# Recurrence of a streaming encoder step: state scaling and gate on ScalarE, decays straight from the running sum, a later spread of v

## Chip, core and metric

One core of one Trainium2 chip. The time is device microseconds of one execution of the whole program; the figure for a kernel is the median of its runs. Engines: PE is TensorE (matmuls), DVE is VectorE, ACT is ScalarE, POOL is GpSimd, SP is SyncE, which issues the DMAs.

## What is computed

One step of an encoder trunk with two layers over 640 tokens: a new stream of 512 tokens ("prompt") and eight running streams of 16 tokens each ("samples"). Layer 0 is an RWKV-7 time mix with a SwiGLU, layer 1 a forgetting attention with a SwiGLU. The change lies in the time mix. Its core, for each of 16 heads of 64 channels, is this recurrence over tokens:

```
w_log = -softplus(-(w0 + tanh(xw @ w1) @ w2)) - 0.5
decay = exp(-exp(w_log))
kk    = normalised(k * k_k)
k     = k * (1 + (a - 1) * k_a)
step:   sa = S @ a_t                      (a_t = -kk, b_t = kk * a)
        S  = S * decay + sa b_t^T + v_t k_t^T
        y  = S @ r_t
```

Outputs are y of both inputs, the last states S, the shifts, and keys, values and log forget values of layer 1.

## The kernel before, in words

The kernel computes the recurrence in chunks instead of token by token. Channels are cut into NF = 8 tiles of 128 (two heads each). For each tile the 640 tokens are five blocks of 128: four prompt blocks in order (NPT = 4) and one that holds the eight samples. Within a block everything is matrices: a triangular system between the tokens is inverted by doubling blocks ("inv", "off", "add"), and between blocks only the state of 64x64 per head is carried (`state_p` for the prompt, `state_s` for the samples).

The order of work is written out by hand. Every engine runs the same loop over **rounds** i = 0 to 7 and a last round, and within a round over 20 **slots** k (`PHASES`, `STEPS`). In one round four tiles are in work at once: tile i + 1 is prepared (`act_prepare`, `pool_prepare`, `dve_prepare`: sigmoids, norms, running sums, decays, scaled keys; from slot 14 its Gram matrices), tile i is inverted (`pe_merge`, `act_blocks`, `dve_merge`), tile i - 1 carries its state (`pe_states`, `act_states`, `dve_states`), and tile i - 2 is normalised and put out. Slots 0, 3, 6, 9, ... are "off" (products L1485 on PE, masked into `off` by DVE L2036), slots 1, 4, 7, 10, ... "add" (L1500 on PE, added into `inv_t` by DVE L2050), slots 2, 5, 8, ... "inv" (ACT packs `inv_f` L1740, PE transposes L1462, ACT copies `inv_n` L1747). An engine executes its instructions in the order of the program; between engines semaphores order them.

The state of tile i - 1 goes through the blocks n = 0 to 3 as "pre", "u" and "out" in slots 3(n+1), 3(n+1)+1 and 3(n+1)+2:
- pre: PE multiplies the state and adds the part of v (L1523, L1525); DVE copies the result to `u_pre` (L2059) and scales the state by the block's decay into `state_d` (L2064). PE's "pre" of block n waits until the new state of block n - 1 is there.
- u: PE applies the inverse (L1531), ACT copies to `u_tok` (L1767).
- out: PE forms y and the new addition to the state (L1536 to L1544); DVE puts decay times addition plus `state_d` into `state_p` (L2071, once per head); ACT copies y (L1770).

The samples have their own steps s_from, s_pre, s_u, s_out and s_state in slots 4, 6, 7, 9 and 11. s_state needs two spread copies: `spread[:, 0]` of u by DVE (L2090, slot 8) and `spread[:, 1]` of v by POOL (L1811, slot 6).

The preparation of tile f = i + 1 that matters here:
- slot 4: ACT loads the table for Ln and Exp and computes the root of the key norm (L1717, L1722).
- slot 5: POOL normalises `kk` (L1843); DVE sums the log decays by a scan into `c_sum` (L1995).
- slot 6: DVE centres the sum into `c_mid` (L1999, a copy of the sample part L2001).
- slot 7: POOL forms `tmp_q` = kk times gate (L1848), turns the gate into the factor of k (L1850) and multiplies k (L1851). DVE takes the logarithms of 12 block decays from the sums (L2006: three of the prompt, L2007: the last one, L2008: eight of the samples) and subtracts the token's own (L2009).
- slot 8: ACT takes four Exps (L1791 to L1794), the last of them over the 12 decays. POOL multiplies r and k of tile i (L1826), DVE normalises the output of tile i - 2 (L1951).
- slots 9 and 10: POOL scales k (L1858), DVE scales tmp_q (L2016).

`act_states` runs ahead of `act_prepare` in a slot, and both come after `act_blocks` of that slot. After the recurrence come the output projection, the first SwiGLU, the projections and attention of layer 1 and the second SwiGLU, all in the same program.

Of the kernel before, what the change touches and what calls it, by code (L numbers as in the profile page):

```python
# [3 lines left out]
P = 128  # L4
# [98 lines left out]
def build(nc, src, dst):  # L103
# [339 lines left out]
    def tile_of(f):  # L443
        return 0 <= f < NF
# [1315 lines left out]

    def act_states(act, f, k):
        for step, n in STEPS[k]:
            if step == "u":
                bank = filled(act, ("u", f, n))
                if n:
                    filled(act, ("y", f, n - 1))
                read(act.activation(u_tok[:, :, :], ps[:, bank, 0:P].rearrange("p (h i) -> p h i", h=2), ACT.Copy), ("u", f, n))  # L1767
            elif step == "out":
                bank = filled(act, ("y", f, n))
                read(act.activation(k_t[:, f, n * P:(n + 1) * P], ps[:, bank, 0:P], ACT.Copy), ("y", f, n))  # L1770
            elif step == "s_from":
                bank = filled(act, ("s_from", f))
                if f:
                    filled(act, ("s_out", f - 1))
                read(act.activation(s_from[:, :, :].rearrange("p q (s t) -> p q s t", s=NS),
                                    ps[:, bank, 0:2 * NS * TS].rearrange("p (s q t) -> p q s t", s=NS, q=2), ACT.Copy), ("s_from", f))
            elif step == "s_u":
                bank = filled(act, ("s_u", f))
                if f:
                    act.wait_ge(S("spread_made"), f)  # L1780
                read(act.activation(su_tok[:, :, :], ps[:, bank, 0:P].rearrange("p (h i) -> p h i", h=2), ACT.Copy), ("s_u", f))
            elif step == "s_out":
                bank = filled(act, ("s_out", f))
                read(act.activation(k_t[:, f, TP:T], ps[:, bank, 0:P], ACT.Copy), ("s_out", f))

    def act_prepare(act, f, k, chain):
        if k == 8:

            act.wait_ge(S("sums_made"), f + 1)
            filled(act, ("ss", f))  # L1790
            act.activation(e_neg[:, :], c_mid[:, :], ACT.Exp, scale=GAMMA)  # L1791
            act.activation(c_mid[:, :], c_mid[:, :], ACT.Exp, scale=-GAMMA)
            act.activation(c_sum[:, :], c_sum[:, :], ACT.Exp, scale=-GAMMA)
            act.activation(decays[:, f % 3, :], decays[:, f % 3, :], ACT.Exp, scale=-GAMMA).then_inc(S("decays_made"), 1)  # L1794

    def pool_rec(pool, i, chain):
        for k in range(SLOTS):
            if tile_of(i + 1) and k == 0:
                pool_squares(pool, i + 1)
            if tile_of(i - 1) and k == 0:  # L1800
                if i - 1:
                    pool.wait_ge(S("state_p_stored"), 32 * (i - 1))
                pool.memset(state_p[:, :, :], 0.0).then_inc(S("state_zeroed"), 1)
            if tile_of(i - 1) and k == 6:

                f = i - 1
                if f:
                    filled(pool, ("s_state", f - 1, 1))
                if f >= 2:
                    filled(pool, ("sv_t", f - 2))  # L1810
                pool.tensor_tensor(spread[:, 1, :, :, :],  # L1811
                                   v_tok[:, SAMPLE, f * P:(f + 1) * P].rearrange("p (h i) -> p h i", h=2).unsqueeze(2)
                                   .broadcast_to([P, 2, NS // 2, HD]),
                                   stream_of_row(), MUL).then_inc(S("v_spread_made"), 1)
            if tile_of(i + 1):
                pool_prepare(pool, i + 1, k, chain)
            if tile_of(i - 1) and k == 13:
                f = i - 1
                for g in range(2):
                    emptied(pool, ("s_state", f, g))  # L1820
                pool.tensor_tensor(state_s[:, :, :], state_s[:, :, :], decays[:, f % 3, NPT:].unsqueeze(2).broadcast_to([P, NS, HD]), MUL) \
                    .then_inc(S("state_s_made"), 1)
            if tile_of(i) and k == 8:

                pool.wait_ge(S("k_decayed"), i + 1)
                pool.tensor_tensor(k_t[:, i, :], r_t[:, i, :], k_t[:, i, :], MUL).then_inc(S("rk_made"), 1)  # L1826
# [13 lines left out]
    def pool_prepare(pool, f, k, chain):  # L1840
# [3 lines left out]
        elif k == 7:  # L1844

            pool.wait_ge(S("kk_normed"), f + 1)
            pool.wait_ge(S("gate_a_made"), f + 1)
            pool.tensor_tensor(tmp_q[:, :], kk[:, :], gate_a[:, :], MUL).then_inc(S("kk_a_made"), 1)  # L1848
            pool.wait_ge(S("kk_a_made"), f + 1)
            chain(pool.tensor_scalar(gate_a[:, :], gate_a[:, :], col("k_a", f), one_minus_ka[:, f:f + 1], MUL, ADD))  # L1850
            pool.tensor_tensor(k_t[:, f, :], k_t[:, f, :], gate_a[:, :], MUL).then_inc(S("k_made"), 1)  # L1851
        elif k == 9:

            pool.wait_ge(S("k_made"), f + 1)
            pool.wait_ge(S("decays_made"), f + 1)
            if f:
                filled(pool, ("bk_tok", f - 1, 2))
            pool.tensor_tensor(bk[:, 1, :], k_t[:, f, :], e_neg[:, :], MUL).then_inc(S("k_decayed"), 1)  # L1858
        elif k in (12, 15):
            n, at = (NPT - 2, slice(0, TP - P)) if k == 12 else (NPT - 1, slice(TP - P, T))  # L1860
            if f >= 2:
                filled(pool, ("y", f - 2, n))
            pool.tensor_tensor(ra[:, f % 2, R_OF, at], r_t[:, f, at], c_mid[:, at], MUL).then_inc(S("r_made"), 1)
# [124 lines left out]
    def dve_prepare(dve, f, k, chain):  # L1988
# [13 lines left out]
        elif k == 7:  # L2002

            d = decays[:, f % 3, :]
            chain.wait()
            dve.tensor_tensor(d[:, 0:NPT - 1], c_mid[:, P - 1:TP - P:P], c_sum[:, P + HD - 1:TP:P], ADD)  # L2006
            dve.tensor_copy(d[:, NPT - 1:NPT], c_mid[:, TP - 1:TP])  # L2007
            chain(dve.tensor_copy(d[:, NPT:], c_mid[:, TP + TS - 1:T:TS]))  # L2008
            dve.tensor_tensor(c_sum[:, :], c_mid[:, :], sig_w[:, :], SUB).then_inc(S("sums_made"), 1)  # L2009
        elif k == 10:  # L2010

# [41 lines left out]
    def dve_states(dve, f, k, chain):  # L2053
        for step, n in STEPS[k]:
            if step == "pre":
# [1 line left out]
                if n:  # L2057
                    filled(dve, ("u", f, n - 1))
                read(dve.tensor_copy(u_pre[:, :, :], ps[:, bank, 0:P].rearrange("p (h i) -> p h i", h=2)), ("pre", f, n))  # L2059
                if n == 0:  # L2060
                    dve.wait_ge(S("state_zeroed"), f + 1)
                else:
                    emptied(dve, ("state", f, n - 1))
                chain.mark(dve.tensor_scalar(state_d[:, :, :], state_p[:, :, :], decays[:, f % 3, n:n + 1], None, MUL))  # L2064
            elif step == "out":
                bank = filled(dve, ("state", f, n))
                chain.wait()
                filled(dve, ("y", f, n))
                for hh in range(2):
                    rows = slice(hh * HD, (hh + 1) * HD)  # L2070
# [653 lines left out]
```

## Time and profile before

| | |
|---|---|
| median of 3 runs | 2049.6 us (2043.78 to 2049.98) |
| profiled execution | 2049.81 us, span in the trace 2048.0 us |
| mean granted clock of TensorE | 0.976 of full speed |
| PE busy | 1944.3 us, 95% of the span |
| DVE busy | 1014.3 us, 50% |
| ACT busy | 760.5 us, 37% |
| POOL busy | 160.2 us, 8% |
| chain that ended last | PE 86%, DVE 8%, issue 3%, ACT 2% |

The span runs from the first to the last instruction that the profiler recorded; the execution's own time has some 2 us around it. Busy is the time in which an engine had an instruction in work. The chain is the sequence of work that ended last, followed back from the last instruction to what released each. A granted clock of 1.00 is 2.4 GHz, 0.50 is 1.2 GHz; a mean between them is a stretch with part of each. An instruction's length in the timeline contains time in which it had started and could not go on. A row of a stretch gives its bounds and length, then the busy time (and number) of PE, PEld (TensorE's weight loads), DVE, ACT and POOL, the mean granted clock, the DMA share and GB/s. Rounds are named by i; in the trace round 2 runs from 347.15 to 397.34 us.

### The profile page before, as it was taken

The numbers are of one execution on the slowest core, as the hardware profiler recorded it, in microseconds if no ns is written. First come the engines' busy times: TensorE is split into PE (matmuls) and PEld (weight loads), VectorE is DVE, ScalarE is ACT, GpSimd is POOL, SyncE is SP. The second block draws the span as 40 slices with busy tenths as digits, with TensorE's granted clock in tenths as the row PEclk, the third lists the DMA queues.
The fourth block names the chain that finished last, engine by engine and source line by source line (L and its number), as shares of the span: only waits on it lengthen the run. The fifth ranks groups of instructions, "written<-read, shape, count | busy, mean of one in ns | idle before, by whom it ended". The sixth has DMA issues, their size and how long they took to land.

```text
span 2048.0 us, 37266 instructions
## 1 busy us (share of the span) xinstructions
PE 1944.3 (95%) x15616; PEld 1842.8 (90%) x15616; DVE 1014.3 (50%) x1820; ACT 760.5 (37%) x1332; POOL 160.2 (8%) x167
## 2 busy tenths in 40 slices
PE   4999898999999899999999999999999999999996
PEld 4999777778877899999999999997689999999996
DVE  7845356777764467332233245175856533223334
ACT  5845254545544134221122233135854422112221
POOL 0000232323230000000000000002300000000000
PEclk9999989989999999999999999999999999999998
DMA  4111000000002222112221122336621221221111
GB/s 176 63 62 50 11 1 15 16 15 15 14 14 68 85 83 81 64 68 78 83 83 56 64 88 83 124 118 247 221 83 63 83 83 53 74 101 62 67 65 65
DMA packets 30325, 150.70 MB, mean 74 GB/s; under 512 B 4784, under 2 KB 7600, under 8 KB 17872
## 3 DMA queue, kind: packets, MB, share of 16 engines
q1 hardware_dynamic: 30160, 148.32, 20.7%
q8 instruction: 126, 2.06, 0.4%
q14 instruction: 39, 0.32, 0.0%
HBM read 137.84 MB, written 10.47 MB: 72 GB/s over the span
## 4 chain that ended last, share of the span: by engine, by line
PE 86%; DVE 8%; issue 3%; ACT 2%; DMA 0%; SPq 0%; DVEq 0%; POOL 0%; ACTq 0%; POOLq 0%
PE ps L682 20%; PE ps L684 20%; PE ps L683 20%; PE ps L1500 3%; PE ps L774 2%; PE ps L775 2%; PE ps L776 2%; PE ps L1485 1%; DVE gram L1984 1%; PE ps L2183 1%; PE ps L1462 1%; PE ps L1381 1%; PE ps L2203 1%; PE ps L1418 1%; PE ps L1531 1%
## 5 line engine op out<-in xcount | busy, mean ns | idle before, releaser
L682 PE MATMUL ps<-x_hi,w_hi 128*128 128x320 f32 x2192 | 680.7, 311 | 24.0 <-DVE x_lo L832 14.9
L684 PE MATMUL ps<-x_hi,w_lo 128*128 128x320 f32 x2192 | 678.0, 309 | 0.0
L683 PE MATMUL ps<-x_lo,w_hi 128*128 128x320 f32 x2064 | 638.0, 309 | 0.0
L677 DVE TENSOR_TENSOR w_lo<-raw,w_hi 128x2048 fp32r<-128x2048 f32 (+3 forms) x109 | 227.3, 2085 | 485.4 <-ACT w_hi L670 485.4
L682 PEld LDWEIGHTS ps<-x_hi,w_hi 128*128 128x128 f32 x2192 | 413.0, 188 | 27.7 <-issue 22.3
L684 PEld LDWEIGHTS ps<-x_hi,w_lo 128*128 128x128 f32 x2192 | 413.2, 188 | 0.0
L683 PEld LDWEIGHTS ps<-x_lo,w_hi 128*128 128x128 f32 x2064 | 388.8, 188 | 0.2
L670 ACT ACTIVATE w_hi<-raw 128x2048 fp32r<-128x2048 f32 (+3 forms) x109 | 190.0, 1744 | 493.4 <-PE ps L684 493.3
L682 PE MATMUL ps<-hid_hi,w_hi 128*128 128x320 f32 x704 | 217.4, 309 | 0.0
L683 PE MATMUL ps<-hid_lo,w_hi 128*128 128x320 f32 x704 | 217.4, 309 | 0.0
L684 PE MATMUL ps<-hid_hi,w_lo 128*128 128x320 f32 x704 | 217.4, 309 | 0.0
L682 PEld LDWEIGHTS ps<-hid_hi,w_hi 128*128 128x128 f32 x704 | 132.4, 188 | 0.0
L683 PEld LDWEIGHTS ps<-hid_lo,w_hi 128*128 128x128 f32 x704 | 132.4, 188 | 0.0
L684 PEld LDWEIGHTS ps<-hid_hi,w_lo 128*128 128x128 f32 x704 | 132.4, 188 | 0.0
L1011 ACT ACTIVATE hid_hi<-gate_h 128x320 fp32r<-128x320 f32 x88 | 41.5, 471 | 208.0 <-DVE gate_h L1064 200.5
L1098 DVE TENSOR_TENSOR h<-h,ps 128x320 f32<-128x320 f32 x96 | 45.5, 485 | 113.3 <-PE ps L684 113.2
L1064 DVE TENSOR_TENSOR gate_h<-ps,gate_e 128x320 f32<-128x320 f32 x80 | 39.3, 491 | 123.4 <-PE ps L684 89.3
L774 PE MATMUL ps<-w_hi,x_hi 128*128 128x256 f32 x320 | 90.6, 283 | 1.0 <-DVE x_lo L832 1.0
L775 PE MATMUL ps<-w_lo,x_hi 128*128 128x256 f32 x320 | 90.4, 283 | 0.0
L776 PE MATMUL ps<-w_hi,x_lo 128*128 128x256 f32 x320 | 90.1, 282 | 0.0
L1984 DVE TENSOR_TENSOR gram<-ps,table 128x512 f32<-128x512 f32 x80 | 51.5, 686 | 42.5 <-PE ps L1424 42.5
L1500 PEld LDWEIGHTS ps<-off,inv_n 64*128 64x128 f32 x864 | 57.0, 202 | 13.7 <-issue 12.4
(265 smaller groups left out, 2811.7 us busy)
## 6 DMA issues: line engine op xcount, KB each, us to landing
raw<-in_w_gate SPq DMA_DIRECT2D x22, 1024.0 KB, 4.8
raw<-in_w_up SPq DMA_DIRECT2D x22, 1024.0 KB, 4.8
raw<-in_w_down SPq DMA_DIRECT2D x16, 768.0 KB, 4.4
raw<-in_w_down SPq DMA_DIRECT2D x16, 640.0 KB, 3.9
raw<-in_w_kv SPq DMA_DIRECT2D x8, 1024.0 KB, 4.9
past_k<-in_past_k SPq DMA_DIRECT2D x8, 1024.0 KB, 7.2
past_v<-in_past_v SPq DMA_DIRECT2D x8, 1024.0 KB, 4.9
raw<-in_w_r SPq DMA_DIRECT2D x4, 1024.0 KB, 6.8
```

The costliest lines, as they stand in the source:

```text
L670: act.activation(w_hi[:, slot, 0:n], raw[:, slot, 0:n], ACT.Copy).then_inc(S("w_hi_made"), 1)
L677: dve.tensor_tensor(w_lo[:, slot, 0:n], raw[:, slot, 0:n], w_hi[:, slot, 0:n].bitcast(F32), SUB) \
L682: pe.matmul(out, w, x, start=start, stop=False)
L683: pe.matmul(out, w, xl, start=False, stop=False)
L684: return pe.matmul(out, wl, x, start=False, stop=stop)
L774: pe.matmul(out, xh, hi[:, k, :], start=k == 0, stop=False)
L775: pe.matmul(out, xh, lo[:, k, :], start=False, stop=False)
L776: return pe.matmul(out, xl, hi[:, k, :], start=False, stop=k == NF - 1)
L1011: act.activation(hid_hi[:, 2 * pair + p // 2, t0:t0 + HALF], gate_h[:, p % 2, :], ACT.Copy, scale=0.5) \
L1098: read(dve.tensor_tensor(h[:, m, t0:t0 + HALF], h[:, m, t0:t0 + HALF], ps[:, bank, 0:HALF], ADD), key)
L1500: mm = pe.matmul(ps[:, bank, (u - u0) * HD:(u - u0 + 1) * HD], inv_n[rows, u, :] if n else tab("even")[rows], off[rows, n % 2, u, :], star ...
L1984: read(dve.tensor_tensor(gram[:, f % 2, hh, slot(u), :, :].rearrange("p (k q) t -> p k q t", k=2), ps[:, bank, :].rearrange("p (k q t) -> ...
```

## The change

Four edits in the recurrence:
- `state_d` is computed by ACT in the new step "pre" of `act_states` (slots 3, 6, 9, 12) by a Copy with a scale per partition, with a semaphore `state_scaled` that DVE's "out" waits for; the scaling L2064 on DVE goes.
- In slot 7 ACT computes the factor of k in `act_prepare` (Identity with scale and bias), after a wait for `kk_a_made`, and signals `gate_k_made`; POOL waits for that, and its L1850 goes.
- The two copies L2007 and L2008 on DVE go. ACT takes the Exp of these nine decays straight from `c_mid` and of the other three in place, ahead of the Exp that overwrites `c_mid`, and waits for its own reads (`decays_read`); `decays_made` is signalled by the Exp of `c_sum`, which is now the last.
- POOL's spread of v (L1811) stands in slot 9 instead of slot 6, for the same tile.

```diff
@@ -1760,7 +1760,15 @@
 
     def act_states(act, f, k):
         for step, n in STEPS[k]:
-            if step == "u":
+            if step == "pre":
+                if n == 0:
+                    act.wait_ge(S("state_zeroed"), f + 1)
+                    if f:
+                        emptied(act, ("state", f - 1, NPT - 1))
+                else:
+                    emptied(act, ("state", f, n - 1))
+                act.activation(state_d[:, :, :], state_p[:, :, :], ACT.Copy, scale=decays[:, f % 3, n:n + 1]).then_inc(S("state_scaled"), 1)
+            elif step == "u":
                 bank = filled(act, ("u", f, n))
                 if n:
                     filled(act, ("y", f, n - 1))
@@ -1784,14 +1792,22 @@
                 read(act.activation(k_t[:, f, TP:T], ps[:, bank, 0:P], ACT.Copy), ("s_out", f))
 
     def act_prepare(act, f, k, chain):
+        if k == 7:
+
+            act.wait_ge(S("kk_a_made"), f + 1)
+            act.activation(gate_a[:, :], gate_a[:, :], ACT.Identity, scale=col("k_a", f), bias=one_minus_ka[:, f:f + 1]) \
+               .then_inc(S("gate_k_made"), 1)
         if k == 8:
 
             act.wait_ge(S("sums_made"), f + 1)
             filled(act, ("ss", f))
             act.activation(e_neg[:, :], c_mid[:, :], ACT.Exp, scale=GAMMA)
+            act.activation(decays[:, f % 3, NPT - 1:NPT], c_mid[:, TP - 1:TP], ACT.Exp, scale=-GAMMA)
+            act.activation(decays[:, f % 3, NPT:], c_mid[:, TP + TS - 1:T:TS], ACT.Exp, scale=-GAMMA)
+            act.activation(decays[:, f % 3, 0:NPT - 1], decays[:, f % 3, 0:NPT - 1], ACT.Exp, scale=-GAMMA).then_inc(S("decays_read"), 1)
+            act.wait_ge(S("decays_read"), f + 1)
             act.activation(c_mid[:, :], c_mid[:, :], ACT.Exp, scale=-GAMMA)
-            act.activation(c_sum[:, :], c_sum[:, :], ACT.Exp, scale=-GAMMA)
-            act.activation(decays[:, f % 3, :], decays[:, f % 3, :], ACT.Exp, scale=-GAMMA).then_inc(S("decays_made"), 1)
+            act.activation(c_sum[:, :], c_sum[:, :], ACT.Exp, scale=-GAMMA).then_inc(S("decays_made"), 1)
 
     def pool_rec(pool, i, chain):
         for k in range(SLOTS):
@@ -1801,7 +1817,7 @@
                 if i - 1:
                     pool.wait_ge(S("state_p_stored"), 32 * (i - 1))
                 pool.memset(state_p[:, :, :], 0.0).then_inc(S("state_zeroed"), 1)
-            if tile_of(i - 1) and k == 6:
+            if tile_of(i - 1) and k == 9:
 
                 f = i - 1
                 if f:
@@ -1846,8 +1862,7 @@
             pool.wait_ge(S("kk_normed"), f + 1)
             pool.wait_ge(S("gate_a_made"), f + 1)
             pool.tensor_tensor(tmp_q[:, :], kk[:, :], gate_a[:, :], MUL).then_inc(S("kk_a_made"), 1)
-            pool.wait_ge(S("kk_a_made"), f + 1)
-            chain(pool.tensor_scalar(gate_a[:, :], gate_a[:, :], col("k_a", f), one_minus_ka[:, f:f + 1], MUL, ADD))
+            pool.wait_ge(S("gate_k_made"), f + 1)
             pool.tensor_tensor(k_t[:, f, :], k_t[:, f, :], gate_a[:, :], MUL).then_inc(S("k_made"), 1)
         elif k == 9:
 
@@ -2003,9 +2018,7 @@
 
             d = decays[:, f % 3, :]
             chain.wait()
-            dve.tensor_tensor(d[:, 0:NPT - 1], c_mid[:, P - 1:TP - P:P], c_sum[:, P + HD - 1:TP:P], ADD)
-            dve.tensor_copy(d[:, NPT - 1:NPT], c_mid[:, TP - 1:TP])
-            chain(dve.tensor_copy(d[:, NPT:], c_mid[:, TP + TS - 1:T:TS]))
+            chain(dve.tensor_tensor(d[:, 0:NPT - 1], c_mid[:, P - 1:TP - P:P], c_sum[:, P + HD - 1:TP:P], ADD))
             dve.tensor_tensor(c_sum[:, :], c_mid[:, :], sig_w[:, :], SUB).then_inc(S("sums_made"), 1)
         elif k == 10:
 
@@ -2057,14 +2070,9 @@
                 if n:
                     filled(dve, ("u", f, n - 1))
                 read(dve.tensor_copy(u_pre[:, :, :], ps[:, bank, 0:P].rearrange("p (h i) -> p h i", h=2)), ("pre", f, n))
-                if n == 0:
-                    dve.wait_ge(S("state_zeroed"), f + 1)
-                else:
-                    emptied(dve, ("state", f, n - 1))
-                chain.mark(dve.tensor_scalar(state_d[:, :, :], state_p[:, :, :], decays[:, f % 3, n:n + 1], None, MUL))
             elif step == "out":
                 bank = filled(dve, ("state", f, n))
-                chain.wait()
+                dve.wait_ge(S("state_scaled"), NPT * f + n + 1)
                 filled(dve, ("y", f, n))
                 for hh in range(2):
                     rows = slice(hh * HD, (hh + 1) * HD)

```

## Rows read from the trace of the kernel before

**Rows 1.** Waits of TensorE, 284 to 705 us: who for whom, total us, times, longest

```profile
PE ps L1523 <- DVE state_p L2071: 6.1, 4, 1.5
PE ps L1500 <- DVE off L2036: 3.8, 6, 0.7
```

**Rows 2.** Busy time by stretch: rounds 2, 3, 4, part of 6; columns as told above

```profile
347.15:397.34 50.19, 46.17 (x558) 39.44 (x556) 38.31 (x93) 26.38 (x59) 15.35 (x12) 1.00 0.05 16
397.34:453.69 56.35, 52.39 (x557) 44.85 (x555) 38.49 (x93) 26.60 (x59) 15.36 (x12) 0.88 0.05 14
453.69:505.39 51.70, 49.26 (x557) 42.01 (x555) 37.45 (x93) 26.27 (x59) 15.38 (x12) 0.93 0.05 15
580.00:588.00 8.00, 8.00 (x47) 7.76 (x47) 3.29 (x8) 1.67 (x6) 1.37 (x1) 0.50 0.00 0
```

**Rows 3.** Timeline of round 2, TensorE: start, length, engine, line, operation, idle before

```profile
357.25 0.42 PE L1541 MATMUL ps<-u_tok,bk_tok 128*128 128x128 f32 x2
...
361.57 1.33 PE L1500 MATMUL ps<-off,inv_n 64*128 64x64 f32 x20 [0.66 <-DVE off L2036]
...
368.33 0.49 PE L1523 MATMUL ps<-state_p,ra 128*128 128x128 f32 x2 [1.54 <-DVE state_p L2071]
...
370.38 1.33 PE L1500 MATMUL ps<-off,inv_n 64*128 64x64 f32 x20
```

**Rows 4.** Timeline of round 2, VectorE

```profile
358.81 2.12 DVE L1995 TENSOR_TENSOR_SCAN c_sum<-table,sig_w 128x640 f32<-128x640 f32 x1
360.96 0.55 DVE L2036 TENSOR_TENSOR off<-ps,merge_tab 128x192 f32<-128x192 f32 x2
...
361.63 0.71 DVE L2064 TENSOR_SCALAR state_d<-state_p,decays 128x128 f32<-128x128 f32 x1
...
362.47 0.70 DVE L1999 TENSOR_TENSOR c_mid<-c_sum 128x512 f32<-128x512 f32 x1
...
364.67 0.74 DVE L2006 TENSOR_TENSOR decays<-c_mid,c_sum 128x3 f32<-128x3 f32 x1
...
365.40 1.52 DVE L2008 COPY decays<-c_mid 128x8 f32<-128x8 f32 x1
...
367.70 0.57 DVE L2071 SCALAR_TENSOR_TENSOR state_p<-ps,decays,state_d 64x64 f32<-64x64 f32 x2
...
368.91 0.82 DVE L1951 TENSOR_TENSOR k_t<-k_t,stats 128x640 f32<-128x640 f32 x1
369.76 0.56 DVE L2036 TENSOR_TENSOR off<-ps,merge_tab 128x192 f32<-128x192 f32 x2
```

**Rows 5.** Timeline of round 2, POOL

```profile
357.05 1.54 POOL L1843 TENSOR_TENSOR kk<-kk,tmp_q 128x640 f32<-128x640 f32 x1 [8.50 <-ACT tmp_q L1722]
358.55 1.04 POOL L1811 TENSOR_TENSOR spread<-v_tok,table 128x512 f32<-128x512 f32 x1
359.54 2.72 POOL L1848 TENSOR_TENSOR tmp_q<-kk,gate_a 128x640 f32<-128x640 f32 x1
362.37 1.38 POOL L1850 TENSOR_SCALAR gate_a<-gate_a,vec,one_minus_ka 128x640 f32<-128x640 f32 x1
363.84 1.56 POOL L1851 TENSOR_TENSOR k_t<-k_t,gate_a 128x640 f32<-128x640 f32 x1
```

**Rows 6.** Timeline of round 2, ScalarE

```profile
356.88 0.26 ACT L1767 ACTIVATE u_tok<-ps 128x128 f32<-128x128 f32 x1
357.03 0.37 ACT L1775 ACTIVATE s_from<-ps 128x256 f32<-128x256 f32 x1
...
364.44 0.83 ACT L1740 ACTIVATE inv_f<-inv_t 128x384 f32<-128x384 f32 x2 [0.19 <-DVE inv_t L2050]
...
369.71 0.20 ACT L1794 ACTIVATE decays<-decays 128x12 f32<-128x12 f32 x1
```

**Rows 7.** Two lines over all tiles: ns shortest, median, longest

```profile
L1995 DVE TENSOR_TENSOR_SCAN c_sum<-table,sig_w x8: 1477/2118/2126, 190.6 to 568.6; 128x640 f32<-128x640 f32 x8
...
L1850 POOL TENSOR_SCALAR gate_a<-gate_a,vec,one_minus_ka x8: 879/1380/1382, 209.0 to 572.2; 128x640 f32<-128x640 f32 x8
```


## Prediction

> **What bounds the kernel now.** I read the busy table first: TensorE is busy for 95% of the span, so only a stretch in which TensorE waits, or runs at a lower granted clock, can give time back. The change sits in the recurrence. From 284 to 705 us, rounds 1 to 7 and the last, the list of TensorE's waits has few lines, and two of them belong to slots that the change touches: 6.1 us in four waits for the new state (L1523 on VectorE's L2071) and 3.8 us in six for the masked block product (L1500 on L2036) [rows 1]. The four stand in rounds 1, 2, 3 and 6. The third view is the table by rounds, cut where POOL squares the keys of the next tile: round 2 takes 50.19 us at full granted clock (2.4 GHz), round 3 56.35 us at a mean of 0.88, round 4 51.70 us at 0.93, and 580 to 588 us in round 6 runs wholly at 0.50 (1.2 GHz) [rows 2]. All three rounds issue the same work (about 557 matmuls). So a fallen clock costs a round 1.5 to 6.2 us, more than any one wait.
>
> Round 2 is the clean one. In it TensorE starts the add of slot 7 (361.57) after 0.66 us idle, the "pre" of tile 2 in slot 9 (368.33) after 1.54 us idle, and the add of slot 10 (370.38) with none [rows 3]. The reason is VectorE: from 358.81 to 370.3 it goes from one instruction to the next without a gap, and much of that is not work [rows 4]. The scan takes 2.12 us; its shortest case, with POOL idle, takes 1.48 [rows 7]. It ends 1.34 us after POOL's spread of v ended (358.55+1.04 = 359.59) [rows 5]. The 3-column sum of the decays takes 0.74 us and ends at 365.41, as POOL's L1851 ends at 365.40; the 8-column copy behind it takes 1.52 us. state_d takes 0.71 us and ends at 362.34, with POOL's L1848 (362.26). POOL waits in turn: L1848 takes 2.72 us there because the scan holds it up. So certain VectorE and POOL instructions exclude each other, and whoever waits, waits to the other's end.
>
> **The change, part by part.**
> 1. state_d goes to ScalarE. VectorE is freed of its 0.71 us (some 0.6 from start to start, as small instructions overlap) in slot 6, ahead of c_mid, and of one more in each of slots 3, 9 and 12, where TensorE doesn't wait for it. ScalarE gets an instruction of 128 columns; u_tok, of that size, delays its follower by 0.15 us (356.88 to 357.03) [rows 6]. In slots 6, 9 and 12 it falls in idle time. In slot 3 it stands ahead of the table load, the roots and u_tok; u_tok ends at 357.14 and its matmul starts at 357.25 [rows 3], so up to 0.15 us per round goes on TensorE's path. I keep 0 to 0.15.
> 2. The two copies leave VectorE's slot 7 and become Exps on ScalarE. The second alone frees 1.5 us, which is all of the 1.54 us wait; L2006 stays. ScalarE gets two more small Exps and one wait on itself; the old one delays its follower by 0.11 us (369.71 to 369.82, itself 0.20 long) [rows 6]. Bounds 0.2 to 0.6 us, and decays_made now comes after the Exp of c_sum. Who waits: POOL's bk and VectorE's bk product, the latter behind the add of slot 10, which ends at 371.71, 1.8 us after decays_made at 369.91. I take nothing for it; if that cover were gone, the 0.2 to 0.6 would count.
> 3. The gate goes from POOL (1.38 us) to ScalarE. ScalarE's nearest row is the pair of inv_f, 640 columns together in 0.83 us. The gate stands in slot 7 behind su_tok and ahead of this pair, which starts at 364.44 after 0.19 us idle and on which TensorE has no wait here [rows 1, 6]. It costs TensorE between nothing and those 0.83 us; I take 0.1, near the lower end, as the idle time and the time until TensorE comes are taken first. POOL's L1851 now waits for it: it moves from 363.84 to about 365.7 (364.44, 0.77 of the shift below, and the half of the gate that finds no idle time), and the POOL product behind it from 365.4 to 367.2.
> 4. The spread of v (1.04 us) leaves its place between kk and L1848. Its new place, slot 9, is followed by the k product that waits for decays_made anyway, and its own reader is in slot 11, after the add that ends at 371.71: nothing. No DMA moves, and no queue of SP is touched.
>
> **The decisive point** is what parts 4 and 3 do to the exclusion. With the spread gone, L1848 starts right after kk: 358.59 plus the 0.09 us between POOL's L1850 and L1851 is 358.68, against 358.81 for the scan. Part 1 shifts both by about the same 0.15 us, as both follow from ScalarE's slot 4. POOL leads by 0.13 us.
> If POOL has it first, the scan waits for 1.54 us of L1848 (the length of L1843, of the same shape) to 360.22, instead of 1.04 us of spread, to 359.59. Its own remaining 1.34 us and the shift of part 1 (0 to 0.15) put its end at 361.56 to 361.71 in place of 360.93. I go on with **+0.77 us**, nearly the upper value; the add of slot 7 follows it. VectorE makes that up before slot 8 (minus 0.6 for state_d, 1.5 for the copy, some tenths of L2006, which finds POOL idle), so the state is ready early and "pre" starts at 366.79 + 0.77 + 0.1 = 367.67: **-0.67 us**. Then VectorE does the spread of u (from 366.9, held to 367.2 by L1851) and at 367.8 meets the following POOL product, which it now finds running: L1951 starts at 369.3 instead of 368.91, ends at 370.1, and the off product of slot 9 starts at 370.1 instead of 369.76. The add of slot 10 follows that by 0.61 us, as it does in slot 7: 370.73, **+0.35 us** against 370.38. Round 1 has no L1951 and keeps the -0.67. Where the clock is down in slots 9 and 10, as in round 3, TensorE comes later than that product and the -0.67 stays. Rounds 4 and 5 show no 1.5 us wait now, and get the +0.35.
> Sum: rounds 1, 3, 6: 3 x -0.67 = -2.0. Rounds 2, 4, 5: 3 x 0.35 = +1.05. Round 7 and the last have no next tile to prepare; they lose only state_d from VectorE, eight instructions, worth 0 to 0.7 each by its row, and by the missing 1.5 us waits nearly nothing: -0.1. Together about -1. The profiled execution took 2049.8 us (span 2048.0 us), 0.2 over the median: 2049.8 - 1 = **2049 us** after rounding.
>
> Does POOL win by 0.13 us? The row nearest to it says that it may not: POOL's L1850 was issued at 362.37, c_mid (L1999) at 362.47, 0.10 us later, and c_mid ran in its usual 0.70 us while L1850 took 1.38 instead of 0.88 [rows 4, 5, 7]. A POOL instruction takes hold later after its start than one of VectorE does; remaining times after a release (1.34 of the scan's 1.48; 1.33 of L1848's 1.54) put the two delays at 0.14 and 0.21 us. That leaves POOL a lead of 0.06 us, near nothing.
> The Trainium skill, "SBUF — State Buffer", section "SBUF: two separate sides", says of the pair of ports shared by the two that whichever instruction starts first gets it for its whole length. By that rule POOL wins and the sum is 2049; the trace agrees that the loser waits in full, and disagrees on the start times in the row of L1850.
>
> **Rivals.**
> A (45%): POOL first, as summed: 2049, give or take 3.
> B (27%): the scan first. It starts at 358.9 and ends at about 360.4, TensorE's own work then sets the add of slot 7 (-0.5), "pre" has no wait (about -2), and L1951 is again held by POOL's later product, so that the add of slot 10 gains 0.9 us. Six rounds by 0.9, more where the clock is low: -5.4 to -8: 2042 to 2044. For it: the row of L1850. Against: the lead that is left.
> C (14%): slower, by TensorE's clock. In A the idle time ahead of the add of slot 7 grows from 0.66 to 1.4 us, in a stretch of small matmuls; if the granted clock then falls there, two slots earlier, a round that lost 1.5 us to the clock (round 4 against round 2) loses 6.2 like round 3. It decides from one or two such rounds more: 2049 + 4.7 to 9.4, 2054 to 2058. For it: three of the rows by round already show falls with waits of 1.5 us or less. Against: the 1.54 us wait goes.
> D (14%): the clock falls less often, since the longest wait is gone. Round 3 like round 2 would be -6.2: 2043 or less. The unchanged kernel itself spreads over 2043.8 to 2050.0, the size of one such round.
> That ScalarE or the order of semaphores undoes the move (a new wait for state_scaled) has no row for it: the four instructions find ScalarE idle in three slots, and their reader comes two slots later.
>
> **Numbers.** A difference under 0.3% (6.1 us) is about what a measurement of this kernel can't tell from none. Faster by more, under 2043.5: most of D, half of B and a little of A, 0.33. Slower by more: C's upper two thirds and a little of A, 0.12. Within: 0.55. The range takes A, most of B and D and the lower half of C: 2040 to 2056. The likeliest case alone is 2046 to 2052.
>
> **What will show it.** state_d and both copies gone from VectorE; the c_mid copy at 0.2 us; "pre" of slot 9 without its 1.5 us wait. If A: L1848 at about 1.55 us, the scan still over 2 us (2.7 or so from its start), waits of 1.4 us at the add of slot 7 and some tenths at slot 10. If B: the scan near 1.48 us, L1848 near 2.8. I am wrong if L1523 still waits for state_p, if TensorE waits for inv_f in slot 8 by over 0.5 us, or if the rounds at full clock aren't within 0.5 us of 50.5 (A) or 49.3 (B).

## The result, and the profile after

| | before | changed |
|---|---|---|
| median of 20 runs each | 2044.91 us | 2052.89 us |
| spread | 2040.86 to 2052.78 us, and one at 2867.85 us | 2047.20 to 2057.21 us |
| profiled execution | 2049.8 us, span 2048.0 | 2048.9 us, span 2047.1 |

The ratio, changed to before, is 1.0033 with a 95% interval of 1.0022 to 1.0044: the change costs 6.7 us (0.0033 x 2045), between 4.5 and 9.0; the execution at 2867.85 us is left out of it. The medians lie 8.0 us apart, within that interval. Both kernels spread over 10 to 12 us, and the profiled execution of before lies high in its spread, that of the changed kernel low in its own. So the two traces have the same span within 1 us, and the difference has to be read in them from stretches, not from sums.

The first view is the list of TensorE's waits, 284 to 705 us, as in [rows 1]:

```profile
PE ps L1500 <- DVE off L2049: 9.3, 9, 1.3
...
PE ps L1462 <- ACT inv_f L1740: 1.9, 7, 0.7
```

The wait for the new state (6.1 us in four) is gone, and so is its line. The wait for the off product has gone from 3.8 us in six to 9.3 us in nine, and its longest from 0.7 to 1.3: six of 1.3 us at the add of slot 7, in rounds 1 to 6, and three at the add of slot 10, 0.95 us in round 5 and 0.3 us in rounds 2 and 3. Sum against sum, 9.9 us of waits became 9.3, so the listed waits don't explain the loss.

Then the timelines of round 5, which keeps the full granted clock up to 527.3 us, beside round 2 of before. TensorE, for [rows 3] (idle time before an instruction in brackets):

```profile
512.11 0.44 PE L1539 MATMUL ps<-v_tok,bk_tok 128*128 128x128 f32 x2
512.61 0.49 PE L1541 MATMUL ps<-u_tok,bk_tok 128*128 128x128 f32 x2
...
517.63 1.33 PE L1500 MATMUL ps<-off,inv_n 64*128 64x64 f32 x20 [1.30 <-DVE off L2049]
...
521.68 0.74 PE L1462 MATMUL ps<-table,inv_f 128*128 128x128 f32 x5
...
523.07 0.49 PE L1523 MATMUL ps<-state_p,ra 128*128 128x128 f32 x2
...
526.02 1.33 PE L1500 MATMUL ps<-off,inv_n 64*128 64x64 f32 x20 [0.95 <-DVE off L2049]
```

VectorE, for [rows 4], and POOL, for [rows 5]; the changed kernel's lines are numbered anew: L2010 is the scan, L2049 the off product, L1966 the multiplication of tile i - 2, L1859 kk, L1864 the kk product, L1866 and L1842 the two k products, L1827 the spread of v:

```profile
514.24 2.75 DVE L2010 TENSOR_TENSOR_SCAN c_sum<-table,sig_w 128x640 f32<-128x640 f32 x1
517.02 0.56 DVE L2049 TENSOR_TENSOR off<-ps,merge_tab 128x192 f32<-128x192 f32 x2
...
518.49 0.22 DVE L2016 COPY c_mid<-c_sum 128x128 f32<-128x128 f32 x1
...
519.55 0.15 DVE L2021 TENSOR_TENSOR decays<-c_mid,c_sum 128x3 f32<-128x3 f32 x1
...
523.22 2.16 DVE L1966 TENSOR_TENSOR k_t<-k_t,stats 128x640 f32<-128x640 f32 x1
525.41 0.56 DVE L2049 TENSOR_TENSOR off<-ps,merge_tab 128x192 f32<-128x192 f32 x2
```

```profile
512.47 1.55 POOL L1859 TENSOR_TENSOR kk<-kk,tmp_q 128x640 f32<-128x640 f32 x1 [8.76 <-ACT tmp_q L1722]
514.10 1.54 POOL L1864 TENSOR_TENSOR tmp_q<-kk,gate_a 128x640 f32<-128x640 f32 x1
521.20 1.55 POOL L1866 TENSOR_TENSOR k_t<-k_t,gate_a 128x640 f32<-128x640 f32 x1 [5.56 <-PE ps L1541]
522.70 2.00 POOL L1842 TENSOR_TENSOR k_t<-r_t,k_t 128x640 f32<-128x640 f32 x1
524.65 1.63 POOL L1827 TENSOR_TENSOR spread<-v_tok,table 128x512 f32<-128x512 f32 x1
```

The order of events is that of case A. L1864 starts at 514.10 right behind kk, the scan at 514.24, 0.14 us later, and POOL keeps its usual 1.54 us while the scan takes 2.75 (2.12 before): it ends at 516.99, 1.35 us after the end of L1864. The add of slot 7 waits 1.30 us in place of 0.66. VectorE's work ahead of slot 8 is short, as was wanted: the copy of c_mid 0.22 us, the decays' sum 0.15, no other copies; the "pre" of slot 9 (523.07) starts with no wait, 1.54 before. Then the second collision: the two k products now stand at 521.2 to 524.7, L1966 is held up by L1842 and in the end takes 2.16 us (0.82 before), the off product starts only at 525.41, when TensorE is already free (525.07), and the add (526.02) waits 0.95 us, where before it had no wait. This is the full form of the second collision, and only round 5 has it. In rounds 2, 3, 4 and 6 the clock has already fallen at the add of slot 7, L1966 takes 1.65 us, and the add of slot 10 waits 0.3 us (rounds 2 and 3) or not at all. Round 2:

```profile
366.57 1.33 PE L1500 MATMUL ps<-off,inv_n 64*128 64x64 f32 x20 [0.31 <-DVE off L2049]
```

ScalarE, slots 3, 4 and 7, for [rows 6]:

```profile
508.51 0.39 ACT L1682 ACTIVATE bk_tok<-ps 128x256 f32<-128x256 f32 x1
508.78 0.41 ACT L1770 ACTIVATE state_d<-state_p,decays 128x128 f32<-128x128 f32 x1
509.20 1.28 ACT L1710 ACT_TABLE_LOAD   x1
...
520.21 0.91 ACT L1798 ACTIVATE gate_a<-gate_a,one_minus_ka,vec 128x640 f32<-128x640 f32 x1
```

state_d (L1770) takes 0.41 us and moves the table load from 0.40 to 0.69 us after the key tokens' start; the 0.29 us come out at TensorE's matmul on u_tok: L1539 at 512.11, L1541 at 512.61, 0.50 later; its two matmuls need 0.28. That is 0.22 us per round, 0 to 0.15 forecast. The gate takes 0.91 us; inv_f's transposes (521.68) lose some 0.28 us by it.

From the start of a round (POOL's square of the keys) to the add of slot 10, at full granted clock, before took 23.23 us (round 2: 347.15 to 370.38) and the changed kernel 23.71 (502.31 to 526.02): **+0.48 us** is what the instructions themselves cost in a round like this one, at full granted clock up to the add of slot 10. No other round of the changed kernel is one.

The last view is the table by stretch, for [rows 2]: rounds 2, 3 and 5, and three of the stretches in which the granted clock is at 1.2 GHz:

```profile
340.56:395.12 54.56, 51.13 (x558) 43.44 (x556) 35.53 (x87) 28.45 (x66) 13.27 (x12) 0.91 0.05 15
395.12:449.55 54.43, 51.03 (x557) 43.39 (x555) 35.70 (x87) 28.47 (x66) 13.28 (x11) 0.91 0.05 14
...
502.31:557.69 55.38, 51.19 (x557) 43.42 (x555) 36.03 (x87) 28.52 (x66) 13.82 (x12) 0.91 0.04 13
...
356.62:363.45 6.83, 6.83 (x39) 6.47 (x36) 2.88 (x11) 2.31 (x6) 2.69 (x2) 0.50 0.01 4
370.28:373.69 3.41, 3.41 (x24) 2.19 (x23) 0.56 (x2) 0.10 (x1) 0.99 (x1) 0.50 0.00 0
...
527.29:537.53 10.24, 10.24 (x67) 8.56 (x65) 2.98 (x9) 2.00 (x7) 2.52 (x3) 0.50 0.01 2
```

Rounds 2 and 3, 50.19 and 56.35 us before, take 54.56 and 54.43. In round 2 of before the clock did not fall. Here it falls at 356.6, right behind the wait at the add of slot 7, and again at 370.3, behind the add of slot 10; rounds 1, 3, 4 and 6 have the first fall at the same place (305.4, 411.2, 465.9, 575.1), round 5 has its only fall at 527.3, behind the second wait. TensorE is busy for the whole of the stretches at 1.2 GHz shown (6.83 of 6.83 us, 3.41 of 3.41, 10.24 of 10.24).

### The profile page after: what moved, and what is told of

Its sections match the earlier page's. It is cut to its first block, busy times and chain, and to the rows that moved or that the text cites. A ratio compares the mean times of both kernels' runs of the same rounds, so it can differ in the third digit from the quotient of the medians.

```text
span 2047.1 us, 37273 instructions
## 1 busy us (share of the span) xinstructions
PE 1943.5 (95%) x15616; PEld 1842.0 (90%) x15616; DVE 997.1 (49%) x1772; ACT 777.4 (38%) x1388; POOL 146.6 (7%) x159
## 4 chain that ended last, share of the span: by engine, by line
PE 85%; DVE 7%; issue 4%; ACT 3%; DMA 0%; SPq 0%; DVEq 0%; POOL 0%; ACTq 0%; POOLq 0%
PE ps L682 20%; PE ps L683 20%; PE ps L684 20%; PE ps L1500 3%; PE ps L774 2%; PE ps L776 2%; PE ps L775 2%; PE ps L1485 1%; DVE gram L1999 1%; PE ps L2191 1%; PE ps L1462 1%; PE ps L1531 1%; PE ps L2211 1%; PE ps L1418 1%; PE ps L1424 1%
## 5 line engine op out<-in xcount | busy, mean ns | idle before, releaser
L774 PE MATMUL ps<-w_hi,x_hi 128*128 128x256 f32 x320 | 90.9, 284 | 1.0 <-DVE x_lo L832 1.0
```

What stands on the lines that cost most here:

```text
L774: pe.matmul(out, xh, hi[:, k, :], start=k == 0, stop=False)
```

## The experiments

Each ratio is to the kernel before, with its 95% interval, both run on the same chip.

**1. The spread of v back in slot 6**, the rest of the change kept.

```diff
-            if tile_of(i - 1) and k == 9:
+            if tile_of(i - 1) and k == 6:
```

> The changed kernel with the spread of v back in slot 6; the other three parts stay. Theory M (the moved spread lets POOL's kk product in ahead of the scan and leaves TensorE idle ahead of the add of slot 7, where the granted clock then falls): the scan is back at about 2.1 us, the wait at the add of slot 7 back at 0.7 us and a little over it, the granted clock no longer falls right behind it in every round, and the time is 3 to 10 us under the changed kernel's: ratio to before 0.995 to 1.000. Rival S (the work put on ScalarE delays the root, u_tok and inv_f): the ratio stays at 1.002 to 1.004.

Measured: 0.9993 (0.9981 to 1.0005); the scan at 2.1 us in all rounds. The waits of TensorE:

```profile
PE ps L1500 <- DVE off L2049: 5.9, 8, 1.0
```

As theory M said: 0.4% better than the change. The three ScalarE parts without the late spread are worth nothing measurable, but they don't cost 0.3% either, so rival S falls as the main cause. The second collision is in this trace too: the waits of 5.9 us are six of 0.7 and, in rounds 4 and 6, one of 0.96 at the add of slot 10, with L1966 at 2.16 us:

```profile
466.42 2.16 DVE L1966 TENSOR_TENSOR k_t<-k_t,stats 128x640 f32<-128x640 f32 x1
```

So it comes from the gate's move and doesn't need the late spread.

**2. The late spread alone** on the kernel before.

```diff
-            if tile_of(i - 1) and k == 6:
+            if tile_of(i - 1) and k == 9:
```

> The kernel before with the spread of v in slot 9 and nothing else. Theory M: the kk product starts ahead of the scan, the scan takes about 2.75 us, the wait at the add of slot 7 grows to about 1.3 us, and VectorE, which still has state_d and the copies, is late for the pre of slot 9 as well: waits there of 1.5 to 2 us; ratio 1.002 to 1.008. Rival S: the move alone costs nothing, ratio 0.999 to 1.001.

Measured: 0.9993 (0.9980 to 1.0005), and here theory M is wrong: the move alone costs nothing. That is the number rival S had given, though S had already fallen as the cause. The waits, and VectorE in round 2:

```profile
PE ps L1500 <- DVE off L2036: 7.5, 6, 1.3
PE ps L1462 <- ACT inv_f L1740: 4.1, 9, 1.1
```

```profile
351.89 2.74 DVE L1995 TENSOR_TENSOR_SCAN c_sum<-table,sig_w 128x640 f32<-128x640 f32 x1
...
355.73 1.82 DVE L1999 TENSOR_TENSOR c_mid<-c_sum 128x512 f32<-128x512 f32 x1
357.48 1.56 DVE L2001 COPY c_mid<-c_sum 128x128 f32<-128x128 f32 x1
...
360.02 0.16 DVE L2008 COPY decays<-c_mid 128x8 f32<-128x8 f32 x1
```

The scan is held (2.74 us) and the wait at slot 7 is 1.3 us, as forecast; the waits for inv_f grow from 1.9 to 4.1 us. But the wait for the state did not come. The POOL products that stood against state_d and the decays run earlier against c_mid (1.82 us) and its copy (1.56), long before the state is needed; the 8-column copy takes 0.16 us. Neither half of the change costs; only both together do. That needed a new theory, J: the late spread lengthens the wait at slot 7, the gate on ScalarE makes POOL's two k products start only after slot 7, where they hold up L1966, and there is a loss only with both.

**3. Two idle matmuls ahead of the add of slot 7**, meant to hold the granted clock.

```diff
                 if part == 0 and f in (0, NF - 1):
                     pe_filler(pe, banks[0])
+                elif part == 0 and n == 2:
+                    pe_filler(pe, banks[0], 2)
```

> The changed kernel with two matmuls without use (256 columns each) ahead of the add of slot 7 in rounds 1 to 6, issued in the time in which TensorE is idle there. Theory M with the clock as its price: the granted clock no longer falls right behind slot 6 in most rounds, though nothing waits less; rounds that took 52.8 to 55.4 us come down to 50.5 to 52, and the time to 4 to 12 us under the changed kernel's, ratio 0.994 to 1.000. If the price is the waits themselves and not the clock (rival W): the rounds stay, or grow by up to 0.3 us each, ratio 1.003 to 1.005. Rival S: as W.

Measured: 1.0053 (1.0036 to 1.0070), a miss, and the edit wasn't what I took it for. TensorE in round 4:

```profile
466.67 1.10 PE L1381 MATMUL ps<-table 128*128 128x256 f32 x4 [1.20 <-DVE off L2051]
467.70 1.33 PE L1502 MATMUL ps<-off,inv_n 64*128 64x64 f32 x20
...
476.10 1.33 PE L1502 MATMUL ps<-off,inv_n 64*128 64x64 f32 x20 [0.96 <-DVE off L2051]
```

The extra matmuls write a bank of the add, whose claim waits for the same off product; they stand behind the wait (1.20 us) and lengthen the path by 1.0 us. What can still be read: the clock no longer falls behind the add of slot 7 in rounds 2 to 6, it falls behind the second wait (at 477.9 in round 4), which is now 0.95 to 1.05 us in each of these five rounds, and rounds 2 to 5 take 54.8 to 54.9 us. Putting the first fall off did not keep the second away. Matmuls in the idle time itself weren't tried.

**4. The scan always first.** POOL's kk product also waits for the scan.

```diff
             pool.wait_ge(S("gate_a_made"), f + 1)
+            pool.wait_ge(S("scanned"), f + 1)
...
-            chain.mark(dve.tensor_tensor_scan(c_sum[:, :], tab("keep"), sig_w[:, :], 0.0, MUL, ADD))
+            dve.tensor_tensor_scan(c_sum[:, :], tab("keep"), sig_w[:, :], 0.0, MUL, ADD).then_inc(S("scanned"), 1)
         elif k == 6:
-            chain.wait()
+            dve.wait_ge(S("scanned"), f + 1)
```

> The changed kernel in which POOL's kk product also waits for the scan, so that the scan always goes first. Theory M: the scan takes about 1.48 us, the wait at the add of slot 7 goes down to 0 to 0.3 us, rounds at full clock take about 49.3 us and the clock falls less often; ratio 0.992 to 0.998, the fastest of these four. Rival S: the scan is short, but TensorE then waits for inv_f of slot 8 or for u_tok instead, and the ratio is 1.000 to 1.003.

Measured: 0.9982 (0.9969 to 0.9995). The scan takes 1.49 us in every round and the wait at slot 7 is gone; the off wait that is left is that of slot 10. The waits, and rounds 2 and 3:

```profile
PE ps L1500 <- DVE off L2050: 4.8, 5, 1.0
```

```profile
341.29:392.34 51.05, 48.12 (x558) 40.50 (x556) 35.31 (x87) 28.41 (x66) 13.83 (x12) 0.97 0.05 16
392.34:446.53 54.19, 51.26 (x557) 43.65 (x555) 35.50 (x87) 28.43 (x66) 13.84 (x12) 0.91 0.05 15
```

The order is worth 0.5% against the change, and leaves the kernel 0.2% under the one before. But rounds 3 to 5 take 54.2 us each, with 10.2 us at the lower clock from behind the add of slot 10 on. L1966's counterpart takes 2.16 us in rounds 2 to 6: the second collision is left, now at full clock in each of them. The profiled execution (2046.2 us) is one of the slower ones of this kernel, which range from 2038.3 to 2046.7.

**5. The gate back on POOL**, the rest of the change kept.

```diff
-            pool.wait_ge(S("gate_k_made"), f + 1)
+            pool.wait_ge(S("kk_a_made"), f + 1)
+            chain(pool.tensor_scalar(gate_a[:, :], gate_a[:, :], col("k_a", f), one_minus_ka[:, f:f + 1], MUL, ADD))
```

> The changed kernel with the gate back on POOL; state_d and the decays stay on ScalarE, the spread of v in slot 9. Theory J (the cost is joint: the late spread lets the kk product ahead of the scan, and the gate on ScalarE pushes POOL's two k products behind slot 8, where they hold up VectorE's L1966 of slot 8 and with it the add of slot 10): the scan stays at 2.75 us and the wait at the add of slot 7 at 1.3 us, but L1966 is back at 0.82 us and the add of slot 10 doesn't wait; ratio 0.996 to 1.001. Rival M alone (the wait at the add of slot 7 and the fall of the clock behind it are the whole cost): ratio 1.002 to 1.004.

Measured: 0.9983 (0.9969 to 0.9998). L1966's counterpart is at 0.82 us in every round, the scan still at 2.75:

```profile
PE ps L1500 <- DVE off L2045: 7.8, 6, 1.3
```

Theory J holds, M alone falls: with all of the first wait in place (7.8 us in six), the time is 0.5% under the change's.

**6. L1966 in slot 10** of the changed kernel.

```diff
-            if tile_of(i - 2) and k == 8:
+            if tile_of(i - 2) and k == 10:
                 dve_normed(dve, i - 2)
```

> The changed kernel with VectorE's multiplication of tile i - 2 (L1966, 1.65 us as it is held up by POOL) in slot 10 instead of slot 8, where VectorE is idle for up to 5 us. Theory J: the wait of 0.9 us at the add of slot 10 goes, the one at slot 7 stays; six rounds by up to 0.9 us less, ratio 0.996 to 1.001. Rival M alone: 1.002 to 1.004.

Measured: 0.9988 (0.9976 to 1.0001). The waits, and rounds 2 and 3:

```profile
PE ps L1500 <- DVE off L2049: 7.8, 6, 1.3
```

```profile
342.00:394.56 52.56, 49.43 (x558) 42.41 (x556) 34.71 (x87) 28.45 (x66) 13.29 (x12) 0.94 0.05 15
394.56:447.36 52.80, 49.57 (x557) 41.90 (x555) 34.94 (x87) 28.51 (x66) 13.25 (x12) 0.94 0.05 15
```

TensorE's listed waits for the off product went from 9.3 to 7.8 us, 1.5 us less. The time went from 1.0033 to 0.9988, 9 us less (the intervals leave 4 to 14). Rounds 2 and 3 take 52.6 and 52.8 us with one fall of 6.8 us each, in place of 54.5 with falls of 6.8 and 3.4. The 3.4 us at half the clock cost 1.7 us, nearly all of the 1.6 to 2.0 us that rounds 2 and 3 gain. Most of what the second collision costs is the second fall of the clock.

**7. The same edit on the kernel before.**

> The kernel before with its L1951 in slot 10 instead of slot 8. It isn't held up by POOL there (0.82 us), and it stands behind the new state, so the wait of 1.5 us at the pre of slot 9 stays; TensorE doesn't wait at the add of slot 10. Theories J and M: no change, ratio 0.998 to 1.001. Theory K: another place for the clock to fall, 0.996 to 1.004.

Measured: 1.0000 (0.9987 to 1.0013). Without the change there is no second collision to remove.

**8. Both mends on the changed kernel** (edits 4 and 6).

> Both mends in one: the scan always ahead of POOL's kk product, and L1966 in slot 10. Theory J: neither wait is left beyond 0.3 us, the rounds at full clock take about 48.5 us, and the kernel beats both; ratio 0.992 to 0.998. Theory K (what decides is where in a round the granted clock falls, and a denser round may fall as often): rounds of 47 us at full clock and of 51 to 54 us beside each other, as with the scan first alone, and a ratio of 0.996 to 1.002.

Measured: 0.9898 (0.9873 to 0.9923), 2024.67 us median. Once more:

> The changed kernel with both mends (scan ahead of POOL's kk product, L1966 in slot 10), once more. Theory J: the ratio is again 0.987 to 0.993, with rounds of 48.4 us at full granted clock.

Measured: 0.9916 (0.9890 to 0.9941), 2023.87 us; ten of the twelve runs of the two lie between 2023 and 2027, two at 2039. The first of the two ratios is better than theory J gave (0.992 to 0.998), the second lies in its range. This version is 0.8 to 1.0% faster than the kernel before and 1.2 to 1.35% faster than the changed one. From the second of them, rounds 2, 3 and 4, then TensorE and VectorE in round 4 (the scan, the off product and L1967, the multiplication of tile i - 2 in its new place):

```profile
337.79:389.36 51.57, 49.58 (x558) 41.85 (x556) 34.25 (x87) 28.51 (x66) 13.24 (x11) 0.93 0.05 15
389.36:437.77 48.41, 46.42 (x557) 39.58 (x555) 34.36 (x87) 28.41 (x66) 13.25 (x11) 1.00 0.05 16
437.77:486.17 48.40, 46.42 (x557) 39.57 (x555) 34.35 (x87) 28.41 (x66) 13.26 (x11) 1.00 0.06 16
```

```profile
451.83 1.33 PE L1500 MATMUL ps<-off,inv_n 64*128 64x64 f32 x20
...
457.27 0.49 PE L1523 MATMUL ps<-state_p,ra 128*128 128x128 f32 x2
...
459.20 1.33 PE L1500 MATMUL ps<-off,inv_n 64*128 64x64 f32 x20
```

```profile
449.69 1.49 DVE L2011 TENSOR_TENSOR_SCAN c_sum<-table,sig_w 128x640 f32<-128x640 f32 x1
...
457.52 0.56 DVE L2050 TENSOR_TENSOR off<-ps,merge_tab 128x192 f32<-128x192 f32 x2
...
461.05 1.04 DVE L1967 TENSOR_TENSOR k_t<-k_t,stats 128x640 f32<-128x640 f32 x1
```

No wait is left at the three instructions that had one, rounds 3 to 5 run at full granted clock in 48.4 us, and the multiplication, 1.04 us in slot 10, lies in time in which VectorE was idle. Round 2 has neither wait and still one fall of 6.8 us (51.57 us). Alone, edit 4 gains 0.5% on the change and edit 6 0.45%; together 1.2 to 1.35%. In these profiled rounds most of the surplus is the clock: the same round that took 54.2 us with one of the two waits left, 10.2 of them at 1.2 GHz, takes 48.4 with none.

**9. Both mends and the late spread, but state_d, copies and gate as before.**

> Both mends and the late spread of v on the kernel before: state_d, the two copies and the gate stay where they were. If the order alone brings the gain: 0.988 to 0.994. Theory J with the parts of the change as the other half of it: VectorE still has state_d and the copies of slot 7, held up by POOL's two k products, and TensorE still waits at the pre of slot 9 (0.5 to 1.5 us) or at inv_f of slot 8: ratio 0.994 to 1.000.

Measured: 1.0141 (1.0120 to 1.0162), outside what either theory gave.

```profile
PE ps L1523 <- DVE state_p L2072: 15.2, 6, 2.5
```

The wait for the state is there six times with up to 2.5 us, and rounds 2 to 5 take 58.0 us at a mean clock of 0.85. With VectorE's work as before, letting the scan go first pushes POOL's instructions onto it: in round 3 state_d takes 1.09 us, the 8-column copy 1.53 and the subtraction behind it 1.62 (0.71, 1.52 and 0.83 in round 2 of before). The three ScalarE parts of the change are worth 2.3 to 2.4% under this order, and nothing measurable under the old one (experiment 1).

**10. Both mends, the gate on POOL.**

> The kernel with both mends and the gate back on POOL. With L1966 in slot 10 the gate's place no longer decides about slot 8; POOL's k products stand earlier, against the decays' sum and L2022 of slot 7. Theory J: within 0.3% of the kernel with both mends, ratio 0.987 to 0.996. If the gate on ScalarE is what keeps slot 7 free: waits at inv_f of slot 8 or at the state, ratio 0.994 to 1.000.

Measured: 1.0032 (1.0016 to 1.0048), worse than either theory gave.

```profile
PE ps L1523 <- DVE state_p L2076: 9.4, 6, 1.6
```

The wait for the state is back at 1.6 us in every round: POOL's four instructions in a row now run up to the decays' sum (1.47 us, 0.15 in the changed kernel) and L2022's counterpart (2.13, 0.82 there). Under this order the gate's place on ScalarE is worth 1.2%.

**11. Both mends, the spread of v in slot 6.**

> The kernel with both mends and the spread of v back in slot 6, where it runs ahead of the scan. Theory J: the scan takes 2.1 us again, TensorE waits 0.7 to 1.0 us at the add of slot 7, nothing else waits; ratio 0.993 to 0.999, so that the late spread is worth 0.4 to 0.8% once the order is mended.

Measured: 0.9969 (0.9957 to 0.9982); the scan at 2.1 us again.

```profile
PE ps L1500 <- DVE off L2050: 4.0, 6, 0.7
```

As forecast: the late spread is worth 0.5 to 0.7% once the order is mended.

**The clock over all executions.** Each execution has a span and a mean granted clock. A mean c between the two levels says that a share 2 (1 - c) of the span ran at 1.2 GHz; here are the means of span and of that time, in us:

| kernel | executions | span | at 1.2 GHz |
|---|---|---|---|
| before (those of the experiments) | 81 | 2044.3 | 87.8 |
| changed | 20 | 2050.7 | 101.5 |
| 1, spread in slot 6 | 12 | 2042.7 | 90.9 |
| 2, late spread alone | 12 | 2042.4 | 87.5 |
| 3, idle matmuls | 6 | 2055.1 | 88.4 |
| 4, scan first | 12 | 2040.9 | 83.0 |
| 5, gate on POOL | 12 | 2043.1 | 82.4 |
| 6, L1966 in slot 10 | 11 | 2043.2 | 89.5 |
| 7, the same on the kernel before | 12 | 2045.1 | 89.7 |
| 8, both mends | 12 | 2025.0 | 64.8 |
| 9, both mends, ScalarE parts as before | 4 | 2070.8 | 135.6 |
| 10, both mends, gate on POOL | 12 | 2050.1 | 102.2 |
| 11, both mends, spread in slot 6 | 12 | 2036.3 | 81.8 |

The changed kernel spends 13.7 us more at 1.2 GHz than before (standard error 1.9). Where TensorE is busy throughout, half of that is lost time, 6.9 us; from one execution of the kernel before to another, time grows by 0.36 us per us at 1.2 GHz, which makes it 4.9. So an estimate of the clock's part is 5 to 7 us, most or all of the loss, and experiments 1, 2, 4, 5 and 6 are all back at 82 to 91 us. The idle matmuls of experiment 3 save 13 us at 1.2 GHz as well, and cost more than that gives back.

## Why the prediction was wrong

The measured time lies in the range, but on the other side of before: 6.7 us slower, 1 us faster forecast. That 2052.9 lies in the range owes something to luck, since the base was too high (last point). The order of events that came true is A's, with C's price on it; C, given 14% and 4.7 to 9.4 us, was the right rival.

- **Who goes first.** Right: POOL, in all six rounds, by a lead of 0.14 to 0.16 us (0.13 forecast). The two delays worked out from the row of L1850 had left 0.06. That the order matters was right as well: turned by a semaphore (experiment 4) it gains 0.5%. The Trainium skill's rule ("SBUF — State Buffer", "SBUF: two separate sides", the first to start holds the pair of ports) is borne out by the six scans, 1.35 us from the end of L1864 to their own; the row of L1850 of before stays against it by 0.1 us.
- **The waits.** Right in place and, at full clock (round 5), nearly in size: 1.30 us at slot 7 (1.4), none at the pre of slot 9, 0.95 at slot 10 ("some tenths" in the text; 1.0 follows from its own -0.67 and +0.35). L1966 is 2.16 us long there (2.3, from 367.8 to 370.1). Mis-sized: ScalarE's slot 3, 0.22 us on TensorE where 0 to 0.15 stood, since state_d took 0.41 us and not u_tok's 0.26; and the gate, 0.28 where I took 0.1. At full clock they add to +0.48 us where +0.35 was forecast. The rounds at full clock, named as a sign (50.5 us), can't be checked: no whole round of the changed trace from 1 to 6 is one.
- **The sum.** This is the step that failed: it gave the clock no term of its own, and kept its falls where they were before: -0.67 us for rounds 3 and 6, which would be at the lower clock in slots 9 and 10 (and for round 1, which has no L1951), +0.35 for rounds 2, 4 and 5 at the full one. Its reason for leaving the second wait out where the clock is down holds: rounds 4 and 6 have none at slot 10, rounds 2 and 3 0.3 us. But in the changed trace the clock falls in other places: right behind the add of slot 7 in rounds 1, 2, 3, 4 and 6, a second time behind that of slot 10 in rounds 2 and 3, and in round 5 behind that of slot 10 alone. So +0.48 fits round 5 only, and the listed waits come to 0.6 us less than before, not more, near the forecast's -1. Over all executions the changed kernel has 13.7 us more at 1.2 GHz, worth an estimated 5 to 7 us of the 6.7. The two profiled executions can't show it, as both have some 54 us at the lower clock between 284 and 650. Experiment 6 shows the same leverage: it takes out 1.5 us of listed waits, 12 us at 1.2 GHz and 9 us of time.
- **The parts.** "Nothing" for the spread's new place was right: in round 5 it runs behind L1842 and is itself held (1.63 us, 1.04 before); what it costs comes from the slot it left, as the forecast had it. The gate's move was costed on ScalarE; its larger effect is on POOL, whose products it moves from slot 7 to slots 8 and 9. I had seen that (365.4 to 367.2) and priced the collision with L1951 as a wait alone, not as a second place for the clock to fall.
- **Rival B** (the scan first) was given 2042 to 2044; when forced it gave 2042.0. The agreement is luck: B was 5.4 to 8 us under a base of 2049.8, and the forced order is 3.7 us under a before of 2045.7. B had the second wait as a smaller gain, and not as a place for the clock to fall. **D** did not occur under the change, and is what experiment 8 reached.
- The base: 2049.6, the median of three runs, was 4.7 us above that of twenty. A forecast of a small difference should not lean on where the profiled execution lies. And 0.3%, which the prediction took for the least that can be told from none, was told with an interval of 0.11% either way.

What stays open: the exact split of the 6.7 us, since the same count leaves some executions' times unexplained by a few us (experiment 4 has 4.5 us less of listed waits than the changed kernel, yet half of its 18.5 us less at 1.2 GHz alone makes up all but 0.5 us of its gain); and why the clock falls. The length of a wait doesn't decide it: the clock fell behind 0.3 us in rounds 2 and 3 of the changed kernel, did not fall in round 2 of before with waits of 0.66 and 1.54, and in experiment 8 falls once in round 2 with neither wait. Idle matmuls in the waits themselves, which could have tested it, weren't run.

## What to carry to other kernels

Before an instruction is moved off the engine that shares its ports with another, write down for each long instruction of the pair which of them starts first before and after, and by how much; here a lead of 0.14 us made a scan of 1.49 us take 2.75. Then count the time at the lower clock over many executions: a single profiled pair showed no difference here. An order that matters should be fixed by a semaphore, not left to a race, and what isn't urgent (here a multiplication of the tile before last) belongs where its engine is idle, not ahead of the product that TensorE waits for. Moves that are each worth nothing can be worth 1% together, and the reverse; so test them in pairs.

## What the runs showed that I had not expected

- Falls of the granted clock repeat from round to round: 54.8 to 54.9 us per round four times over with the extra matmuls, 54.2 three times with the scan first, 58.0 four times in experiment 9. The round at full clock takes 48.4 us in experiment 8. In the rounds of experiments 4 and 8 one wait of 0.95 us per round stood between 54.2 and 48.4.
- ScalarE's scaled copy of 128 columns from SBUF takes 0.38 to 0.41 us, against 0.26 to 0.28 for its copies of the same size from PSUM. How much of that is the source and how much the scale per partition isn't separated; the gate, 640 columns with a scale and a bias per partition, took 0.91 us, the plain copy of 640 columns (L1757), also from SBUF, 0.74.
